# First stream of a decoder step: top-k of heads 2 to 7 as asides, queries by units of weights, u and v gathers alternating from pick 8

## What was changed

In the first pass the queries are projected by units of four chunks (two heads) and the scores of heads 2 to 7 are placed at steps 0 to 8 in place of 5 to 29. Top-k of these heads leaves VectorE's trunk: it becomes a generator that the stream of steps advances, in windows of steps given by a table; the exponentials of these groups on ScalarE go by steps as well. GpSimd, which before issued v rows 0 to 7 in one burst ahead of u row 8, now issues one u row and one v row in turn from pick 8 on. VectorE's trunk of the second pass awaits the last score of the first. (Left out below: a loop that only gets a name.)

```diff
--- before.py
+++ after.py
@@ -50,6 +50,9 @@
 LAG = 8
 ROWS_APART = 56
 FIRST = 40
+SECOND = 40
+FIRST_WINDOWS = ((0, 0), (0, 8), (8, 20), (20, 32), (32, 42))
+INLINE = 2
 HEAD = 40
 WIDE = 64
 CLOSE = 56
@@ -110,7 +113,7 @@
         return step_base(p) + (0, TILE1)[i - 1], step_base(p) + (TILE1, 2 * HEAD)[i - 1]
     if p:
         return step_base(p) + OVER, step_base(p) + NSEL - LATEST
-    return step_base(p) + FIRST, step_base(p) + FIRST + WIDE
+    return step_base(p) + FIRST_WINDOWS[-1][1] + 2, step_base(p) + FIRST + WIDE + 2
 
 
 def topk_parts(p, i):
@@ -142,7 +145,7 @@
 
     jobs = [(at[:-1], "dve" if at[0] == "xo" else "act", 2 if at[0] in ("xo", "sk", "n") else 1, 1) for at in FIRST_TAIL]
     for h in range(2, PH):
-        jobs += [(("pq", c), "act", 1, 1) for c in queries_before(h)] + [(("sc", h), "act", 2, 1)]
+        jobs += [(("pq", c), "act", 1, 1) for c in queries_of(0, h)] + [(("sc", h), "act", 2, 1)]
     return jobs
 
 
@@ -247,19 +250,26 @@
     return tuple(range(2 if h == 1 else 2 * h + 2, min(2 * h + 4, 2 * PH)))
 
 
+def queries_of(p, h):
+
+    if p:
+        return queries_before(h)
+    return () if h % 2 else tuple(range(2 * h + (2 if h == 2 else 0), 2 * h + 4))
+
+
 def places(p):
 
     mine = phase_jobs(p)
     late = [k for k, j in enumerate(mine) if j[0] == ("pq", 0)][0]
     early = [k for k, j in enumerate(mine) if j[0] == ("c", 0)][0]
     if p == 0:
-        score = {("sc", h): (0, 0, 5, 11, 15, 19, 24, 29)[h] for h in range(PH)}
+        score = {("sc", h): (0, 0, 0, 0, 4, 4, 8, 8)[h] for h in range(PH)}
         at, out = 0, []
         for j in mine:
             at = score.get(j[0], at)
             out.append(at)
         return out
-    begin, end = step_base(p - 1) + (FIRST if p == 1 else LAG + 2), step_base(p)
+    begin, end = step_base(p - 1) + (SECOND if p == 1 else LAG + 2), step_base(p)
     if p % 2:
         stretches = [(0, late, begin, end - CLOSE)]
     else:
@@ -769,7 +779,9 @@
 
         def head_window(p, k):
 
-            ends = [AHEAD[p, "sc", h + n - 1] for h, n in head_groups(p)] + [FIRST if p == 0 else step_base(p) + CARRY if carries(p) else step_base(p) - OVER]
+            if p == 0:
+                return FIRST_WINDOWS[k]
+            ends = [AHEAD[p, "sc", h + n - 1] for h, n in head_groups(p)] + [step_base(p) + CARRY if carries(p) else step_base(p) - OVER]
             return ends[k], ends[k + 1]
 
         def turns_to(p, i, h=PH - 1):
@@ -989,17 +1001,15 @@
                 gather(tables[1], vrow, v % NV, v).then_inc(v_in[v % NV], 16)
 
             for m in range(STEPS_IN_ALL):
-                if m == NU:
+                if m == LAG:
                     pool.wait_ge(job_done, JOB[0, "xo", 1] + 1)
-                    for v in range(NV):
-                        gather_values(v)
                 if m < len(picks):
                     if m == 0 or turn_of_pick(m) > turn_of_pick(m - 1):
                         pool.wait_ge(idx_done, turn_of_pick(m))
                     if m >= NU:
                         pool.wait_ge(u_read, m - NU + 1)
                     gather(tables[0], urow, m % NU, m).then_inc(u_in[m % NU], 16)
-                if m >= LAG + NV:
+                if m >= LAG:
                     gather_values(m - LAG)
 
 
@@ -1381,7 +1391,7 @@
                 else:
                     first_tail(norm_transposes)
                 for h in range(0 if p else 2, PH):
-                    for c in queries_before(h):
+                    for c in queries_of(p, h):
                         project((p, "pq", c), c, hT)
                     begin((p, "sc", h))
                     await_evac(pe, (p, "pq", 2 * h + 1))
@@ -1454,6 +1464,7 @@
             asides += [(final_steps(t)[0], final_square, (t,)) for t in range(NTILE - 1)]
             asides += [(step_base(2 * DEPTH - 1) + at, copy_rows, (i,)) for i, at in ((0, -8), (1, CARRY + 8), (2, 2 * NSEL - LATEST + GRP))]
             asides += [(step_base(1) - 8, copy_beside, ())]
+            asides += [(first + (after - first) * 6 // SEGS + 1, group_exps, (0, k)) for k, (first, after) in enumerate(FIRST_WINDOWS) if k]
             asides.sort(key=lambda a: a[0])
 
             def peer_to(n):
@@ -1717,11 +1732,12 @@
                         e = act.activation(S[i][on, cols], ps[on, BANK[name] + i // 2, i % 2 * 256:i % 2 * 256 + 256], ACT.Copy)
                     e.then_inc(act_evac, 1)
                     for k, (h0, some) in enumerate(head_groups(p)):
-                        if k and h == h0 + some - 1:
+                        if p and k and h == h0 + some - 1:
                             group_exps(p, k - 1)
-                k = len(head_groups(p)) - 1
-                peer_to(head_window(p, k)[1] - 1)
-                group_exps(p, k)
+                if p:
+                    k = len(head_groups(p)) - 1
+                    peer_to(head_window(p, k)[1] - 1)
+                    group_exps(p, k)
 
             for p in range(2 * DEPTH):
                 if not p:
@@ -1828,15 +1844,23 @@
                                          in1=last_g[0:rows, :], op0=ALU.mult, op1=ALU.mult).then_inc(y_done, 1)
 
             asides, going = [(p, i) for p in range(2 * DEPTH) for i in range(1, len(GROUPS[p % 2]))], []
+            asides[:0] = [(0, -k) for k in range(INLINE, len(FIRST_WINDOWS))]
+
+            def aside_steps(p, i, k):
+
+                if i > 0:
+                    return topk_steps(p, i, k)
+                first, after = FIRST_WINDOWS[-i]
+                return first + round((after - first) * k / SEGS)
 
             def aside_to(n):
 
                 while asides:
                     p, i = asides[0]
                     if not going:
-                        going.append([0, top_k(p, i)])
+                        going.append([0, top_k(p, i) if i > 0 else top_group(p, -i)])
                     k, work = going[0]
-                    if topk_steps(p, i, k) > n:
+                    if aside_steps(p, i, k) > n:
                         return
                     going[0][0] += 1
                     if next(work, "end") == "end":
@@ -1984,13 +2008,6 @@
 
                 kept = (tiles_to(p, 0) - 1) % TSLOT
                 h, n = head_groups(p)[k]
-                first, after = head_window(p, k)
-                at = [0]
-
-                def breathe():
-                    at[0] += 1
-                    peer_to(first + round((after - first) * at[0] / SEGS))
-
                 emptied((p, "sc", h + n - 1))
                 heads, lists = range(h, h + n), range(2 * h, 2 * (h + n))
                 part = {a: S[0][:, a * P:(a + 1) * P] for a in lists}
@@ -2006,36 +2023,44 @@
 
                 each(lists, lambda a: dve.max(m16[:, a, 0:8], part[a]))
                 each(lists, lambda a: dve.max_index(i16[:, a, 0:8], m16[:, a, 0:8], part[a]))
-                breathe()
+                yield
                 if k and carries(p):
                     weigh_group(p, k - 1)
                 each(lists, lambda a: dve.match_replace(part[a], m16[:, a, 0:8], part[a], LOWEST))
                 each(lists, lambda a: dve.max(m16[:, a, 8:16], part[a]))
-                breathe()
+                yield
                 each(lists, lambda a: dve.max_index(i16[:, a, 8:16], m16[:, a, 8:16], part[a]))
                 candidates(all_cand, h, n)
-                breathe()
+                yield
                 each(heads, lambda a: dve.max(tops[:, a, 0:8], cand[a]))
                 each(heads, lambda a: dve.max_index(pos[:, a, 0:8], tops[:, a, 0:8], cand[a]))
-                breathe()
+                yield
                 each(heads, lambda a: dve.match_replace(cand[a], tops[:, a, 0:8], cand[a], LOWEST))
                 each(heads, lambda a: dve.max(tops[:, a, 8:16], cand[a]))
-                breathe()
+                yield
                 each(heads, lambda a: dve.max_index(pos[:, a, 8:16], tops[:, a, 8:16], cand[a]))
                 dve.tensor_scalar(gneg[:, h:h + n], best[:, :, 0], -1.0, None, ALU.mult).then_inc(gexp_in, n)
                 split_places(h, n)
-                breathe()
+                yield
                 marks = mark_table(S[0][:, h * 256:(h + n) * 256])
                 ch.link(mark_places(marks, h, n))
-                breathe()
+                yield
                 ch.link(mark_keys(marks, h, n))
-                breathe()
+                yield
                 for half in (8, 4, 2, 1):
                     add_half(marks, half)
                 expert_ids(marks, h, n, idx[:, kept, where], layer_of(p)).then_inc(idx_done, n)
-                breathe()
+                yield
                 if k and not carries(p):
                     weigh_group(p, k - 1)
+                if p == 0 and k == len(FIRST_WINDOWS) - 1:
+                    weigh_group(p, k)
+
+            def heads_inline(p, k):
+
+                first, after = head_window(p, k)
+                for at, part in enumerate(top_group(p, k)):
```

(18 more changed lines are left out.)

## The computation

```python
q = jnp.einsum('td,de->te', t, w_pq).reshape(T, PEER_HEADS, 2, PEER_HALF)      # 8 heads, 2 x 128
s = jnp.einsum('thpk,hpnk->thpn', q, sub_keys.astype(q.dtype)).astype(jnp.float32)  # 128 keys
s1, i1 = lax.top_k(s[:, :, 0], PEER_TOPK)                                       # 16
s2, i2 = lax.top_k(s[:, :, 1], PEER_TOPK)
cand = (s1[..., :, None] + s2[..., None, :]).reshape(T, PEER_HEADS, PEER_TOPK * PEER_TOPK)
cidx = (i1[..., :, None] * N_KEYS + i2[..., None, :]).reshape(T, PEER_HEADS, PEER_TOPK * PEER_TOPK)
top_s, pos = lax.top_k(cand, PEER_TOPK)
idx = jnp.take_along_axis(cidx, pos, axis=-1).reshape(T, PEER_HEADS * PEER_TOPK)
g = jax.nn.softmax(top_s, axis=-1)
...
    ue = jnp.take(peer_u, ib, axis=0)                       # 128 rows of 1024 per token
    a = jax.nn.gelu(jnp.einsum('td,ted->te', tb, ue))
    ve = jnp.take(peer_v, ib, axis=0)
    return jnp.einsum('te,ted->td', gb * a, ve)
```

## Baseline

| | before |
|---|---|
| time, median of 3 runs | 4121.95 us (4120.48 to 4128.55) |
| the profiled execution's own time | 4122.23 us |
| its span in the trace | 4120.4 us |
| TensorE matmul busy | 3280.7 us (80%) |
| VectorE busy | 2929.9 us (71%) |
| GpSimd busy | 2642.7 us (64%) |
| ScalarE busy | 1011.3 us (25%) |
| bytes moved, mean rate | 1522.37 MB, 369 GB/s |
| of these the indirect gathers | 1208.11 MB |

### One profiled run, no edit

How to read it: one execution, slowest core, us unless ns; L and a number is a source line. 1 busy time by engine, 2 the same in 40 slices (tenths; PEclk the granted TensorE clock), 3 DMA queues, 4 the chain that set the end, 5 groups by cost and what they waited for, 6 DMA issues and landing times. The chain is left out here.

```text
span 4120.4 us, 37106 instructions
## 1 busy us (share of the span) xinstructions
PE 3280.7 (80%) x11224; PEld 1951.2 (47%) x11224; DVE 2929.9 (71%) x5930; ACT 1011.3 (25%) x2939; POOL 2642.7 (64%) x2318
## 2 busy tenths in 40 slices
PE   9999989899789798775858768897777866756666
PEld 6876646665545236664344426664544422222211
DVE  2110589987668878787776779997767777676654
ACT  1001331121323321122223421121313322221233
POOL 0000476676567677787677686777757777777775
PEclk9999999999899899887979879898889989988877
DMA  6445799999999999999999989999899999999998
GB/s 222 143 143 194 272 348 387 371 403 407 374 403 408 383 402 405 403 404 407 409 405 403 401 309 397 405 403 406 351 404 405 409 408 408 402 411 409 409 410 336
DMA packets 462382, 1522.37 MB, mean 369 GB/s; under 512 B 41220, under 2 KB 45604, under 8 KB 462184
## 3 DMA queue, kind: packets, MB, share of 16 engines
q0 software_dynamic: 331776, 1208.11, 74.6%
q1 hardware_dynamic: 130408, 311.90, 20.1%
HBM read 1512.62 MB, written 7.23 MB: 369 GB/s over the span
## 5 line engine op out<-in xcount | busy, mean ns | idle before, releaser
L981 POOL DMA_INDIRECT urow<-in_peer_u_dram,idx x1152 | 1341.3, 1164 | 1022.5 <-DVE idx L1913 438.0
L981 POOL DMA_INDIRECT vrow<-in_peer_v_dram,idx x1152 | 1299.2, 1128 | 438.4 <-issue 316.7
L1049 PE MATMUL ps<-vrow,diag 128*128 128x512 f32 (+1 forms) x2068 | 988.3, 692 | 398.0 <-DMA vrow<-in_peer_v_dram,idx 352.9
L1076 PE MATMUL ps<-RH,W 128*128 128x256 f32 (+1 forms) x4544 | 1179.5, 422 | 127.5 <-DMA W<-in_w_in_dram 45.4
L1076 PEld LDWEIGHTS ps<-RH,W 128*128 128x128 f32 x4544 | 894.8, 198 | 419.3 <-issue 99.7
L1781 DVE CUSTOM_DVE_ANT_0 urow<-urow,T 128x1024 f32<-128x1024 f32 x712 | 869.2, 1223 | 207.7 <-DMA urow<-in_peer_u_dram,idx 166.0
L1797 DVE SCALAR_TENSOR_TENSOR X<-vrow,wts,X 128x1024 f32<-128x1024 f32 x590 | 758.9, 1286 | 133.8 <-issue 119.2
L1049 PEld LDWEIGHTS ps<-vrow,diag 128*128 128x128 f32 (+1 forms) x2068 | 334.0, 196 | 1001.1 <-issue 796.0
L1781 DVE CUSTOM_DVE_ANT_0 urow<-urow,ps 128x1024 f32<-128x1024 f32 x376 | 456.2, 1218 | 282.6 <-DMA urow<-in_peer_u_dram,idx 278.2
L1480 ACT ACTIVATE gel<-dots 128x4 f32<-128x4 f32 x288 | 58.9, 205 | 1859.9 <-DVE dots L1781 1837.1
L1076 PE MATMUL ps<-RB,W 128*128 128x256 f32 (+1 forms) x1024 | 256.2, 411 | 11.1 <-DVE RV L2212 5.6
(11 more groups left out here) (271 smaller groups left out, 2311.1 us busy)
## 6 DMA issues: line engine op xcount, KB each, us to landing
W<-in_w_in_dram SPq DMA_DIRECT2D x56, 2048.0 KB, 18.9
W<-in_w_pq_dram SPq DMA_DIRECT2D x16, 2048.0 KB, 19.0
urow<-in_peer_u_dram,idx POOLq DMA_INDIRECT x1152, 16.4
vrow<-in_peer_v_dram,idx POOLq DMA_INDIRECT x1152, 16.4
W<-in_w_a_out_dram SPq DMA_DIRECT2D x8, 2048.0 KB, 18.9
W<-in_w_b_out_dram SPq DMA_DIRECT2D x8, 2048.0 KB, 19.2
W<-in_w_mix_o_dram SPq DMA_DIRECT2D x8, 2048.0 KB, 14.1
W<-in_w_xq_dram SPq DMA_DIRECT2D x8, 2048.0 KB, 19.2
```

Of the source, the lines that this page charges most:

```text
L981: return pool.indirect_dma_start(ring[:, slot, :], None, table, bass.IndirectOffsetOnAxis(ap=idx[:, q % TSLOT, e:e + 1], axis=0))
L1049: o = pe.matmul(out, diag[:, pe_turn[m] % NDIAG, 0:rows], vrow[:, m % NV, b * 512:(b + 1) * 512], start=m in pe_first, stop=m in pe_last)
L1076: m = pe.matmul(pf(name), slot(u)[:, k, c % BLK * P:c % BLK * P + P], src[:, k, 0:ncols(name[0] % 2)], start=(k == 0), stop=(k == KC - 1))
```

## Timing with the edit

Change in run time: +0.32%.

| | before | after |
|---|---|---|
| time, median of 11 runs | 4121.95 us (4117.24 to 4128.55) | 4135.35 us (4132.92 to 4140.28) |
| ratio to before, 95% interval | | 1.0032 (1.0023 to 1.0040) |
| the profiled execution's span | 4120.4 us | 4131.8 us |
| TensorE / VectorE / GpSimd busy | 3280.7 / 2929.9 / 2642.7 us | 3271.3 / 2928.4 / 2640.1 us |
| bytes moved, mean rate | 1522.37 MB, 369 GB/s | 1522.37 MB, 368 GB/s |

A forecast was written before the change was run, and what follows sets the result against it. Transfers were taken to bound the kernel from 450 us on. Of 24 us lacking up to 700 us, blamed on VectorE freeing rings late, half was counted: 4122 - 12 = 4110 us, between 4095 and 4126.

The forecast's parts named there:

- transfers bound this kernel: From 450 us to the end transfers bound the kernel, at 404 GB/s from 1400 to 1700 us, their bytes unchanged.
- VectorE's wait for scores (22.0 us): VectorE's wait before the first maximum of a group, from 450 to 700 us; most of the 22.0 us was expected to go.
- GpSimd's 25.5 us of waiting for v slots: GpSimd's wait for a v slot, cited beside VectorE freeing the rings late; no share of its own was forecast.
- The gain expected of u rows that no longer stand behind a burst of eight v rows: With u8 no longer behind eight v rows, some of VectorE's 15.6 us wait before a dot product was to go.
- The prediction's strongest way to a slower kernel: Early weight loads and alternating v rows hold u rows back; VectorE waits 10 us more; 4132 us; slower by over 0.2%: 0.16.
- The late top-k parts it feared: In the slower case, the last top-k parts fall on the next trunk as u rows are held back; no separate size.
- The 24 us lacking up to 700 us: Four stretches from 450 to 700 us lack 9650 GB/s us against 404 GB/s, 24 us; the most that can come back.

The follow-up runs named there:

- run 409: Not a run label: 409 GB/s is a rate in the run that moved the next pass's parameter transposes behind sixteen sums in the changed kernel; 4123.11 us.

## Looking back

### Why the prediction was wrong

The prediction was 4110 us (4095 to 4126), 12 us faster; the kernel took 4135.35 us, 13.4 us slower. The main cause is TensorE's order of work: the queries and scores of heads 4 to 7, and the transposes of the next pass's parameters that follow them in its program, came ahead of TensorE's first sum of a v row. That sum moved from 479.5 to 510.1 us, the ring of eight v slots stayed full, and GpSimd stood 39.9 us before one gather with the u rows behind it. With the scores of heads 4 to 7 placed later in the changed kernel, and with them the last four chunks of queries and the transposes, it took 4118.88 us: the whole loss is gone. With the transposes alone moved behind sixteen sums it took 4123.11 us: 12.2 of the 13.4 us are gone. So the early queries and scores alone cost no time that could be measured, and the loss came with the transposes behind them; the transposes ahead of the first sum without the early scores were not run.

The lateness isn't paid in proportion. With the transposes moved, the first sum was still 21.5 us later than before and GpSimd's wait 30.9 us long, and the time was level with the kernel before (ratio 1.0002, 0.9992 to 1.0011): the 7.1 us that transfers lost from 470 to 520 us came back up to 640 us, where they ran at 385 GB/s against 359 before. In the changed kernel they ran at 365 GB/s there. Why the last 9.1 us of lateness took this gain with them stays open.

- That transfers bound this kernel held. From 1400 to 1700 us they ran at 404 GB/s before and 405 after, the bytes of the whole kernel are the same, and the loss is in the stretches where they ran slower: from 470 to 520 us 352 against 253 GB/s, worth 12.3 us, and from 430 to 720 us as a whole 356 against 332 GB/s. Over these 290 us the four variants of the changed kernel go with their times: 356 GB/s with the scores later (4118.88 us), 352 with the transposes moved (4123.11 us), 339 with top-k in line (4134.83 us) and 336 with the burst of v rows back (4135.62 us).
- The step that failed is the claim that scores brought to steps 0 to 8 come earlier at no cost, so that VectorE's wait for scores (22.0 us) turns into time won. It looked at VectorE, which receives the scores and which it held to free the rings late, and not at TensorE, which makes them. TensorE's matmuls ran in the order of its program: two times 14.05 us of projections, the scores and a 7.1 us wait for the next pass's parameters were put ahead of the first sum. The prediction's sum had no term for that, although the row that it cites for GpSimd's 25.5 us of waiting for v slots names TensorE's sums, and not VectorE, as what ended the wait. VectorE's wait for scores did fall, from 22.0 to 11.2 us, but its wait for u rows rose from 15.6 to 41.8 us, 29.4 us of it in one piece behind the gather that GpSimd held back.
- The scores weren't needed so early. The windows in the diff start top-k of heads 4 and 5 at step 20 and of heads 6 and 7 at step 32, and they were placed at steps 4 and 8. Placed at 16 and 28 they made the kernel no slower than before (ratio 0.9993, 0.9983 to 1.0002).
- The gain expected of u rows that no longer stand behind a burst of eight v rows didn't come. With the burst back in the changed kernel the time was 4135.62 us: while v row 8 waits for the first sum, the order of the rows ahead of it is worth nothing measurable. What it is worth without that wait was not run.
- The prediction's strongest way to a slower kernel had nearly the right time (4132 us) by the wrong road. It blamed early weight loads and the alternation for holding the u rows back. The transfers ran at only 253 GB/s from 470 to 520 us, so it was not for want of bandwidth that the u rows came late, and TensorE waited only 2.9 us for query weights from 430 to 620 us, as against 2.8 us before; the u rows were held by a wait in GpSimd's own program. The late top-k parts it feared count for nothing measurable either: with them in line again the time was 4134.83 us.
- The 24 us lacking up to 700 us were put down to VectorE. That was too much. With the scores placed later the kernel was only 3.1 us under the 4121.95 us of before (ratio 0.9993, 0.9983 to 1.0002, no gain that can be told from none). In the changed kernel from 520 to 640 us GpSimd issued gathers with no wait over 0.3 us, and the rate was still 365 GB/s against 359 before; with the transposes moved it was 385 GB/s with waits no longer. So how early the slots come free does not by itself set the rate in that stretch.

The Trainium skill, in "PSUM — Partial Sum Buffer", section "Engine vs sequencer instructions", says that matmuls start and complete in program order and that GpSimd's queue is a strict FIFO. The trace agrees with both: no sum began before the 7.09 us wait ahead of it was over, and no u row was issued in the 39.87 us in which the v row ahead of it waited.

### What to carry to other kernels

Before work is placed earlier on an engine, list what then stands behind it in that engine's program, and follow the buffers that this later work frees: here a first sum 30.6 us late went with 13.4 us of time lost, though one 21.5 us late cost no time that could be measured. Look, too, at what the moved work pulls along: here it was transposes with a wait for their load that came ahead of the sum. Where one queue feeds two rings in turn, a full ring stops the other as well, so the consumer of either can starve the whole stream. Place work by when its result is read, not as early as it can run.

### What the runs showed of the hardware

A gather of 512 KB took GpSimd 0.93 to 0.94 us in its shortest form with 0.30 us to the next, but in the changed kernel from 515 to 620 us the means were longer, although behind the 39.9 us wait, which the first of them ends, no wait is longer than 0.3 us:

```profile
L993 POOL DMA_INDIRECT vrow<-in_peer_v_dram,idx x38 | 42.8, 1127 | 51.1 <-PE ps L1059 42.6 <-issue 8.5
L993 POOL DMA_INDIRECT urow<-in_peer_u_dram,idx x37 | 41.3, 1116 | 11.3 <-issue 11.3
```

That is about 1.12 + 0.30 = 1.42 us for 524,288 bytes, an estimate of 369 GB/s from these rows, and from 515 to 615 us the transfers, nearly all of them gathers, moved 361 GB/s. With the transposes moved the same stretch moved 384 GB/s at nearly the same means (1118 and 1114 ns), and from 520 to 550 us of that run 409 GB/s, 12.01 of 12.26 MB by the queue of the gathers. Gathers almost alone can thus run as fast as the 404 GB/s of the stretches in which weights load beside them, but did not hold it for 100 us; whether GpSimd's issue sets the slower pace, or the transfers hold the issue back, no run here separates.
